# Paged attention: latent pages turned, rounded and split in pairs

**Profile.** How to read it: one execution, slowest core, us unless ns; L and a number is a source line. 1 busy time by engine, 2 the same in 40 slices (tenths; PEclk the granted TensorE clock), 3 DMA queues, 4 the chain that set the end, 5 groups by cost and what they waited for, 6 DMA issues and landing times. The chain is left out here.

```text
span 2011.2 us, 30614 instructions
## 1 busy us (share of the span) xinstructions
PE 1787.9 (89%) x10530; PEld 1507.0 (75%) x10530; DVE 1055.6 (52%) x1978; ACT 736.7 (37%) x1580; POOL 355.0 (18%) x534
## 2 busy tenths in 40 slices
PE   3999999667969987999999999997698899999799
PEld 2986887444547774998888888886487888888587
DVE  4133000575656774575775765766522656557611
ACT  6233111223522231454544544543322454554200
POOL 1000000322300001332232232230110222133300
PEclk9999999888979995999999999999799899999899
DMA  4201221402010002321232232230421011012221
GB/s 129 74 21 58 68 74 59 137 18 64 10 67 1 1 1 68 81 63 48 55 87 54 52 87 54 54 85 3 151 85 55 26 47 47 23 47 78 86 94 52
DMA packets 133515, 118.93 MB, mean 59 GB/s; under 512 B 48241, under 2 KB 114754, under 8 KB 133250
## 3 DMA queue, kind: packets, MB, share of 16 engines
q1 hardware_dynamic: 128018, 109.61, 19.2%
q10 hardware_dynamic: 5360, 7.59, 1.1%
HBM read 98.23 MB, written 18.91 MB: 58 GB/s over the span
## 5 line engine op out<-in xcount | busy, mean ns | idle before, releaser
L1548 PE MATMUL pg_k<-keys_queries,latents_high 128*128 128x288 f32 x2048 | 375.8, 305 | 0.0
L1548 PEld LDWEIGHTS pg_k<-keys_queries,latents_high 128*128 128x128 f32 x2048 | 296.0, 189 | 0.4 <-issue 0.4
L1665 DVE TENSOR_REDUCE ss<-sq_p 128x8 f32<-128x512 f32 x256 | 174.7, 682 | 145.5 <-ACT sq_p L1615 145.0
L2119 PE MATMUL rg_z<-x_odd_high,rg_w_parts 128*128 128x364 f32 (+1 forms) x960 | 242.3, 332 | 8.5 <-DVE x_odd_low L210 8.5
L1615 ACT ACTIVATE sq_p<-pg_k 128x512 f32<-128x512 f32 x256 | 153.0, 598 | 230.7 <-PE pg_k L1548 222.2
L1548 PE MATMUL pg_k<-keys_queries,latents_low 128*128 128x288 f32 x1024 | 219.9, 296 | 0.0
L2119 PEld LDWEIGHTS rg_z<-x_odd_high,rg_w_parts 128*128 128x128 f32 x960 | 172.0, 190 | 10.7 <-issue 10.1
L1548 PEld LDWEIGHTS pg_k<-keys_queries,latents_low 128*128 128x128 f32 x1024 | 163.7, 188 | 0.0
L2119 PE MATMUL rg_z<-x_odd_low,rg_w_parts 128*128 128x364 f32 (+1 forms) x480 | 158.5, 330 | 0.0
L456 PE MATMUL pz<-w_even_high,x_even_high 128*128 128x512 f32 (+5 forms) x360 | 135.2, 375 | 12.5 <-DVE w_even_low L210 6.4
L1660 DVE TENSOR_TENSOR latents_low<-pg_c,latents_high 128x256 fp32r<-128x256 f32 x256 | 107.7, 421 | 49.4 <-ACT latents_high L1608 45.5
(11 more groups left out here) (375 smaller groups left out, 3300.2 us busy)
## 6 DMA issues: line engine op xcount, KB each, us to landing
cp<-in_cache_ckv SPq DMA_DIRECT2D x256, 128.0 KB, 2.0
w_even<-in_w_in_even SPq DMA_DIRECT2D x32, 256.0 KB, 2.6
wu<-in_w_in_odd SPq DMA_DIRECT2D x10, 512.0 KB, 3.9
wg<-in_w_in_odd SPq DMA_DIRECT2D x10, 512.0 KB, 5.1
norm_xs<-in_x_p SPq DMA_DIRECT2D x8, 512.0 KB, 3.6
kr<-in_cache_kr SPq DMA_DIRECT2D x256, 16.0 KB, 1.8
out_w<-in_w_out_even SPq DMA_DIRECT2D x8, 512.0 KB, 4.6
out_res<-in_x_p SPq DMA_DIRECT2D x8, 512.0 KB, 4.4
```

What stands on the lines that cost most here:

```text
L1548: mm = pe.matmul(pk[p % 2][:, a, 0:WIDE + HQ // 2], w[:, p % CS, k, :], WQ[:, b % 2, k, s, a, :], start=(m == 0 and k == 0), stop=(m == 2 ...
L1665: dve.tensor_reduce(ss[:, p // NPG % 2, p % NPG, :], sq[:, p % 2, :, :], X, ALU.add).then_inc(summed, 1)
L2119: mm = pe.matmul(pz[z][:, j, 0:m], w[:, k, :], x[:, k, t0:t0 + m], start=(k == 0 and part == 0), stop=(k == KC - 1 and part == 2))
```

**Starting point.**

| | before |
|---|---|
| median of 3 runs | 2017.79 us (2012.87 to 2017.88) |
| span of the profiled execution, the only time that the profile gives for it | 2011.2 us |
| first and last expanding matmul of the paged stage start at | 806.6 and 1396.9 us |
| TensorE, matmuls busy | 1787.9 us (89%) |
| VectorE busy | 1055.6 us (52%) |
| ScalarE busy | 736.7 us (37%) |
| GpSimd busy | 355.0 us (18%) |

**Task.**

```python
def mla_keys(ckv_n, kr, pos, w_ukv, kh_norm):
    kv = (ckv_n @ w_ukv).reshape(B, T, MLA_HEADS, MLA_NOPE + MLA_V)
    k_nope, v = kv[..., :MLA_NOPE], kv[..., MLA_NOPE:]
    k = jnp.concatenate([k_nope, jnp.broadcast_to(kr[:, :, None, :], (B, T, MLA_HEADS, MLA_ROPE))], axis=-1)
    k = rmsnorm(k, kh_norm)
    k = jnp.concatenate([k[..., :MLA_NOPE], apply_rope(k[..., MLA_NOPE:], pos)], axis=-1)
    return k, v
...
    def page_step(carry, p):
        phys = page_table[:, p]
        pos = p * PAGE_SIZE + jnp.arange(PAGE_SIZE)
        k, v = mla_keys(ckv_pool[layer, phys], kr_pool[layer, phys], pos, w_ukv, kh_norm)
        s = jnp.einsum('bqhd,bkhd->bhqk', q, k, preferred_element_type=F32)
        return update(carry, s, v), None
```

**Change tried.** A pair of pages shares one PSUM tile of one bank (two such tiles, where each page had half a bank), one ScalarE copy and one VectorE subtraction of 512 elements, and its four transposes stand together, at even pages. The rounded and split latents are held for two pairs in place of three pages. The norm weights and rotations are held in SBUF for the first stages of the even layer alone, but for `kh_norm`, which is also used in `paged`.

```diff
-    c.kh_norm = table(even, "kh_norm", [P, QKD], True)
+    c.kh_norm = table(layer, "kh_norm", [P, QKD], True)
...
-    R, KR, KQ, CS = CACHED, KEYS, 3, 3
+    R, KR, KQ, CS = CACHED, KEYS, 3, 2
...
-        ch = c.sb(ctx, "latents_high", [P, CS, 2, P], F32R)
-        cl = c.sb(ctx, "latents_low", [P, CS, 2, P], F32R)
+        ch = c.sb(ctx, "latents_high", [P, CS, 2, 2, P], F32R)
+        cl = c.sb(ctx, "latents_low", [P, CS, 2, 2, P], F32R)
...
-        pc = [c.ps(ctx, f"pg_c{i}", [P, 2, P]) for i in range(2)]
+        pc = [c.ps(ctx, f"pg_c{i}", [P, 2, 2, P]) for i in range(2)]
...
-                def turn(p):
-                    g, j = p // GP, p % GP
+                def turn(q):
+                    g, j = 2 * q // GP, 2 * q % GP
                     if j == 0:
                         pe.wait_ge(pages_in[g % KR], IN * (g // KR + 1))
-                    if p >= 2:
-                        pe.wait_ge(low_kept, p - 1)
-                    for k in range(2):
-                        mm = pe.transpose(pc[p % 2][:, k, :], cp[:, g % R, j, k * P:(k + 1) * P], c.ident[:, :])
+                    if q >= 2:
+                        pe.wait_ge(low_kept, q - 1)
+                    for e in range(2):
+                        for k in range(2):
+                            mm = pe.transpose(pc[q % 2][:, e, k, :], cp[:, g % R, j + e, k * P:(k + 1) * P], c.ident[:, :])
                     mm.then_inc(turned, 1)
...
-                    pe.wait_ge(low_kept, p + 1)
+                    pe.wait_ge(low_kept, p // 2 + 1)
...
                 for p in range(NPAGES + LAST):
-                    if p + 2 < NPAGES:
+                    if p + 2 < NPAGES and p % 2 == 0:
                         if p == 2:
                             turn_keys(0)
                             pe.wait_ge(krT_kept, 1)
                         if p % GP == 2:
                             turn_keys(p // GP + 1)
-                        turn(p + 2)
+                        turn(p // 2 + 1)
...
-                def high(p):
-                    act.wait_ge(turned, p + 1)
-                    if p >= CS:
-                        act.wait_ge(expanded, p - CS + 1)
-                    act.activation(ch[:, p % CS, :, :], pc[p % 2][:, :, :], ACT.Copy).then_inc(high_kept, 1)
+                def high(q):
+                    act.wait_ge(turned, q + 1)
+                    if q >= CS:
+                        act.wait_ge(expanded, 2 * (q - CS + 1))
+                    act.activation(ch[:, q % CS], pc[q % 2][:, :, :, :], ACT.Copy).then_inc(high_kept, 1)
...
-                def low(p):
-                    dve.wait_ge(high_kept, p + 1)
-                    dve.tensor_tensor(cl[:, p % CS, :, :], pc[p % 2][:, :, :], ch[:, p % CS, :, :].bitcast(F32),
+                def low(q):
+                    dve.wait_ge(high_kept, q + 1)
+                    dve.tensor_tensor(cl[:, q % CS], pc[q % 2][:, :, :, :], ch[:, q % CS].bitcast(F32),
                                       ALU.subtract).then_inc(low_kept, 1)
...
-                    if p + 2 < NPAGES:
-                        low(p + 2)
+                    if p + 2 < NPAGES and p % 2 == 0:
+                        low(p // 2 + 1)
...
-            constants_of = constants_in_sbuf(c, d, layer)
             with ExitStack() as even:
                 lasting = even.enter_context(ExitStack())
                 sample = even.enter_context(ExitStack())
                 with ExitStack() as m:
+                    constants_of = constants_in_sbuf(c, d, layer, m)
```

More of the change, by code:

```diff
@@ L152, in ps, with constants_in_sbuf @@
         return ctx.enter_context(self.nc.psum_tensor(name, shape, F32))
-def constants_in_sbuf(c, d, even):
+def constants_in_sbuf(c, d, layer, even):
     nc = c.nc
@@ L1547, in expand @@
                             for k in range(2):
-                                mm = pe.matmul(pk[p % 2][:, a, 0:WIDE + HQ // 2], w[:, p % CS, k, :], WQ[:, b % 2, k, s, a, :],
+                                mm = pe.matmul(pk[p % 2][:, a, 0:WIDE + HQ // 2], w[:, p // 2 % CS, p % 2, k, :], WQ[:, b % 2, k, s, a, :],
                                                start=(m == 0 and k == 0), stop=(m == 2 and k == 1))
@@ L1579, in _ @@
                 turn(0)
-                turn(1)
                 for p in range(NPAGES + LAST):
-                    if p + 2 < NPAGES:
+                    if p + 2 < NPAGES and p % 2 == 0:
                         if p == 2:
@@ L1636, in _ @@
                 high(0)
-                high(1)
                 for p in range(NPAGES + LAST):
-                    if p + 2 < NPAGES:
+                    if p + 2 < NPAGES and p % 2 == 0:
                         if p == 2:
@@ L1643, in _ @@
                             keep_keys(p // GP + 1)
-                        high(p + 2)
+                        high(p // 2 + 1)
                     if p < NPAGES:
@@ L1736, in _ @@
                 low(0)
-                low(1)
                 for p in range(NPAGES + LAST):
-                    if p + 2 < NPAGES:
-                        low(p + 2)
+                    if p + 2 < NPAGES and p % 2 == 0:
+                        low(p // 2 + 1)
                     if p < NPAGES:
```

**Outcome.** Change in run time: +0.51%.

| | before | after |
|---|---|---|
| median of 9 runs | 2014.84 us (2005.65 to 2018.83) | 2023.9 us (2018.87 to 2028.3) |
| ratio | | 1.0051, 95% interval 1.0031 to 1.0071 |
| span of the profiled execution | 2011.2 us | 2017.1 us (its run took 2018.87) |
| first to last addition of rotary scores (start to start) | 579.1 us | 588.1 us |
| VectorE busy | 1055.6 us | 1040.4 us |

The account below looks back on a forecast made before the run. TensorE was taken to bound the paged stage, busy for 194.32 of 200 us. From 2018 us, 7 added for the moved turn and 4 taken off for the other groups and VectorE's relief gave 2021 us, 8 in 10 between 2006 and 2031.

Parts of the forecast that it names:

- The turns in a row: TensorE, paged stage: four turns in a row take about 0.44 us instead of 0.48, at most 5 us gained.
- The moved turn: TensorE, before the page keys' turn: a page's turn leaves the wait, 0.16 us more in some 44 groups, 7 us.
- VectorE's relief: VectorE, paged stage: a pair's subtraction takes 0.68 us, not 0.84; with the other groups about 4 us back.
- The strongest way to the other side: Paged stage: VectorE's backlog sets most waits, its 20 us mostly return; with denser turns 2003 us; chance of faster 0.24.
- The tables: Outside the paged stage: the same tables are loaded and the same sums done, so nothing was expected.

Follow-up runs that it names:

- both put back: The changed kernel with pages turned one by one and the subtraction page by page again, the pair's rounding copy kept: 2014.95 us, ratio 1.0019.

**Why the prediction was right, and where it was not.**

The forecast was 2021 us, most likely within 0.3% of the kernel before, with a lean to slower; measured were 2023.9 against 2014.84 us, slower by 0.51% (0.31 to 0.71%). That the two numbers lie 3 us apart is in part luck: the sum started from 2018 us, the median of three runs, where nine runs give 2014.84. The change itself was forecast at +3 us and came out at +9 to +10. The main cause is the one that carried the sum: TensorE's turn of the page keys must wait for VectorE's addition of the rotary scores to an earlier group, and the change takes work out of the time in which TensorE would wait while it lengthens VectorE's chain to that addition. The idle time of the weight loads before that turn rose from 25.5 to 35.6 us, in 49 groups of 64 before and after. The stretch, from the start of the first addition of rotary scores to that of the last, rose from 579.1 to 588.1 us in the profiled executions. With nothing done but to put the addition ahead of the subtraction and the sum of squares, the changed kernel took 1999.58 us, 0.9924 of the kernel before (0.9900 to 0.9948), and its stretch 564.6 us.

*The turns in a row.* The forecast said that four transposes standing together take 0.44 us where two take 0.24. The trace shows 0.45 us from weight load to weight load. This step was right, and small.

*The moved turn.* The forecast said that a turn which had filled the wait (0.24 us) is done outside it afterwards, in some 44 groups, for 7 us in all. In the changed kernel with the subtraction done page by page again, the stretch took 585.0 us; with the pages also turned one by one again (the turns spread), it took 579.3. That is 5.7 us, of which the idle time before the key turn shows 4.4 (31.8 against 27.4). With the subtraction by pair the same move made 4.2 us (588.1 against 583.9), of which that idle time shows 1.8. The mechanism was right and the size a little high. Groups that wait are 49 by the trace, where 44 were counted from the code.

*VectorE's relief.* Here the sum went wrong. It took 4 us off for a relieved VectorE and for groups that don't wait. No row or working stood behind this term. VectorE is relieved: two subtractions of 421 ns became one of 689, and with both engines' copies done in halves the stretch grew by 2.3 us (590.4 against 588.1). But the forecast left out where the pair's subtraction stands. It falls on even steps of the loop, and all additions stand at even steps, behind it in the same queue. There 0.42 us became 0.69 us, while the time that was freed lies at the odd steps, where no addition stands. With the turns spread, pairing the subtraction lengthened the stretch from 579.3 to 583.9 us; with the turns in pairs, from 585.0 to 588.1. The term had the wrong sign: 3.1 to 4.6 us more instead of 4 less. These two sizes are told by stretches of one execution each; the whole times don't resolve them. With the measured 5.7 for the moved turn and 3.1 in this term's place the sum is 2018 + 5.7 + 3.1 = 2027 us from the base of 2018 that was used then, or 2024 from the median of nine runs.

*The strongest way to the other side* was that VectorE's backlog, not the order, sets these waits, and that the spared 20 us return for the most part (2003 us). It fell. Taking instructions off VectorE and ScalarE by merging them brought 2.3 us of the stretch; moving the addition a few places ahead, with the same work, brought 23.5 (588.1 to 564.6).

*The tables* of norm weights and rotations, held for the first stages alone, were expected to bring nothing. The kernel before with only them moved took 2014.69 us, 1.0019 of the unchanged one (0.9999 to 1.0040), with the stretch at 578.8 us against 579.1.

What such a pairing could have gained can be told as well. It is worth 2.0 us of the stretch once the wait is gone (564.6 against 566.6 us in the unpaired kernel with the addition ahead), too little to be told in the whole time. With the wait in place it costs 9.0 us.

Why the key turn has to wait at all can be read in the code: turned keys and rotary scores share one PSUM tile of one bank, `pg_r`, and the tiles of the changed kernel fill all eight banks. The Trainium skill, "PSUM — Partial Sum Buffer", section "Terms", says that TensorE writing and VectorE or ScalarE reading the same bank, in the same quarter of its partitions, at once is an error. No run here shows that, and a kernel with the two in separate banks wasn't tried.

What stays open: starting from the changed kernel with the turns spread and the subtraction by page (579.3 us), the two causes add up to 5.7 + 4.6 = 10.3 us singly and to 8.8 together (588.1 - 579.3); they overlap, and how was not followed up. Nor is it known why the stretch fell by 4.2 us with the turns spread while the key turn's idle time fell by 1.8. The stretches come from one execution each, on more than one chip. Three kernels with the same order of turns and subtractions (the one before, the same with its tables moved, the changed one with both put back) gave 579.1, 578.8 and 579.3 us, a spread of half a microsecond; how far one kernel's executions differ wasn't measured.

**What to carry to other kernels.**

When instructions are merged to save their fixed cost, ask which step of an in-order queue the merged one now stands at, and what stands behind it that another engine waits for: here 0.15 us was saved per pair on VectorE, and TensorE paid more. Work that fills a wait is free where it is and costs time once it is moved out of it, so for each moved piece look whether its old place was in front of a wait. A short instruction on which the bounding engine waits goes to the earliest place in its queue where its inputs are ready: that alone took 0.6% off the kernel before, and it brought the changed kernel from 1.0051 of the kernel before to 0.9924, more than the whole change was about.

**What the runs showed of the hardware.**

Two things were not expected. First, a wait's releaser can be misnamed by the profile: 18.4 us of idle weight loads were put down to GpSimd's sequencer (POOLq), and they went to nothing when only VectorE's order was changed. Rows by releaser can shift between kernels though no more groups wait, so the sum over an instruction's rows on one engine is what to compare: the rows of the matmuls that name the addition rose from 14 groups to 43, and in the rows of the weight loads 49 groups waited in both kernels.

Second, executions enter the stage at different clocks. In the profiled execution of the kernel before, TensorE is granted the full 2.4 GHz (1.00) from 810 us on (the column behind the five busy times):

```profile
805.00:810.00 5.00, 4.49 (x26) 4.09 (x25) 1.64 (x5) 1.88 (x6) 4.40 (x12) 0.67 0.12 30
810.00:815.00 5.00, 4.14 (x31) 3.77 (x31) 2.21 (x5) 2.56 (x9) 2.29 (x6) 1.00 0.32 88
815.00:820.00 5.00, 5.00 (x39) 4.78 (x37) 3.16 (x8) 2.20 (x7) 1.83 (x5) 1.00 0.25 64
```

In that of the kernel with the key turn behind the pair's turn it stays at 1.2 GHz (0.50) until 820 us, though matmuls fill 3.66 and then 5.00 us of the last two 5 us:

```profile
810.00:815.00 5.00, 3.66 (x13) 2.11 (x11) 2.36 (x7) 1.20 (x2) 2.28 (x6) 0.50 0.10 30
815.00:820.00 5.00, 5.00 (x21) 5.00 (x22) 1.38 (x2) 0.71 (x2) 4.14 (x11) 0.50 0.22 62
820.00:825.00 5.00, 4.19 (x28) 3.88 (x27) 1.30 (x2) 2.18 (x7) 0.46 (x1) 0.89 0.36 99
```

The first addition starts at 819.5 us in the one and at 829.8 in the other. That is 10 us, as much as the whole effect under study, and a reason to compare stretches inside a stage, where the clock is full, beside whole times. Most of it arose ahead of the stage: the first expanding matmul starts at 806.6 us in the one and at 814.9 in the other, so some 2 us arise between it and the first addition. What the clock costs there wasn't measured, and whether the entry differs by kernel or only by execution was not settled.
